# Scan stage of a hybrid encoder layer: two heads at a time, one spreading matmul, projection tiles from the first step

## What was changed

The pairs are reordered so that a step holds two neighbouring heads of one direction, whose outputs go to partitions 0 to 63 and 64 to 127 of one bank; their matmuls alternate. Both parts of the sums lie in one zero-filled tile of 128 partitions, so one matmul spreads them. Eight steps each have one projection tile, the first in step 0; the second half of the tiles goes to another bank. There are six weight buffers for four and four c_grown buffers for two. VectorE adds a projection tile in every odd pair from pair 3, behind the arguments and the mask, and adds the last one behind the loop.

```diff
--- before.py
+++ after.py
@@ -1479,14 +1479,17 @@
     HPG = HEADS // GROUPS
     LATE = 4
     AHEAD = 3
-    WEIGHTS = 4
+    WEIGHTS = 6
+    GROWN = 4
+    STEPS = PAIRS // 2
+    LOW = 32
     Y, SP, BC = 0, 4, 7
 
-    OUT_FROM, OUT_BANK = 3, 3
-
-    SPLIT_AFTER = [OUT_FROM + OUT_STEP * (n + 2) for n in range(OUT_SPLIT)]
+    OUT_BANK = (3, 0)
+
+    SPLIT_AFTER = [9, 13]
     BC_EARLY = (7, 0, 7)
-    X_EARLY, X_LATE = ((1, 0), (2, 0), (3, 0)), ((3, 0), (3, GW), (2, 0))
+    X_EARLY, X_LATE = ((1, 0), (2, 0), (3, 0)), ((1, 0), (1, GW), (2, 0))
     SMALL = 6
 
     ATT = slice(0, D_ATT // P)
@@ -1515,7 +1518,7 @@
             late[name] for name in ("w_raw", "w_hi", "w_lo", "mix_hi", "mix_lo", "x1", "norm2", "ones"))
         ident = sb("ident", [P, P])
         upto = sb("upto", [P, 2, OWN])
-        minus = sb("minus", [H2, H2], F32R)
+        minus = sb("minus", [P, H2], F32R)
         d_skip = sb("d_skip", [P, TILES])
         gain = sb("gain", [P, TILES])
         eps = sb("eps", [P, 1])
@@ -1524,13 +1527,12 @@
         xdt = sb("xdt", [P, 2, NCH, D_SSM])
         neg_cs = sb("neg_cs", [P, NCH, H2])
 
-        cs_hi = sb("cs_hi", [H2, OWN], F32R)
-        cs_lo = sb("cs_lo", [H2, OWN], F32R)
+        cs = sb("cs", [P, OWN], F32R)
         cb = sb("cb", [P, GROUPS, 2, PACKED])
         arg = sb("arg", [P, 2, NCH, CH])
         m = sb("m", [P, WEIGHTS, PACKED])
         grown = sb("grown", [P, 2, OWN])
-        c_grown = sb("c_grown", [P, 2, OWN])
+        c_grown = sb("c_grown", [P, GROWN, OWN])
         y = sb("y", [P, TILES, OWN])
         sq = sb("sq", [P, 2, OWN])
         rstd = sb("rstd", [P, GROUPS, OWN])
@@ -1539,6 +1541,7 @@
         sums_loaded = sem("sums_loaded")
         const_loaded = sem("const_loaded")
         eps_set = sem("eps_set")
+        zeroed = sem("zeroed")
         minus_made = sem("minus_made")
         late_loaded = sem("late_loaded")
         w_loaded = [sem(f"w_loaded{i}") for i in range(W_SLOTS)]
@@ -1586,12 +1589,16 @@
             bank, at = (X_EARLY, X_LATE)[g][c]
             return ps[0:CH, bank, at:at + GW]
 
+        def out_bank(o):
+            return ps[:, OUT_BANK[o // (KD // 2)], 0:OWN]
+
         def bc_bank(g, sc):
             return ps[0:CH, BC_EARLY[sc] if g == 0 else BC, 0:OWN]
 
         def pair(n):
 
-            return n // 2, n % 2, n % 2 * HEADS + n // 2
+            h, d = n // 4 * 2 + n % 2, n // 2 % 2
+            return h, d, d * HEADS + h
 
         block = ctx.enter_context(nc.Block())
 
@@ -1622,7 +1629,7 @@
                 act.wait_ge(arg_made, NCH * (n + 1))
                 wait(act, c_grown_made, n - 1)
                 act.activation(grown[:, n % 2], ps[:, SP + n % AHEAD, 0:OWN], ACT.Exp).then_inc(grown_made, 1)
-                wait(act, y_done, n - WEIGHTS + 1)
+                wait(act, y_done, (n - WEIGHTS) // 2 + 1)
                 for at, sc, first, end in beyond(d):
                     act.activation(m[0:CH, n % WEIGHTS, at:at + end - first], ps[0:CH, SP + n % AHEAD, first:end], ACT.Exp,
                                    bias=neg_cs[0:CH, sc, col:col + 1]).then_inc(spread_read, 1)
@@ -1653,11 +1660,12 @@
             mix_high(ATT)
             w_high(0)
             act.wait_ge(cs_turned, 1)
-            act.copy(cs_hi[:], ps[0:H2, SP, 0:OWN]).then_inc(cs_hi_done, 1)
+            act.wait_ge(zeroed, 2)
+            act.copy(cs[0:H2], ps[0:H2, SP, 0:OWN]).then_inc(cs_hi_done, 1)
             for n in range(PAIRS):
                 exps(n)
-                if n % 2 == 0 and n // 2 + 1 < OUT_STEPS:
-                    w_high(n // 2 + 1)
+                if n % 4 == 0 and n // 4 + 1 < OUT_STEPS:
+                    w_high(n // 4 + 1)
                 if n in SPLIT_AFTER:
                     w_high(OUT_STEPS + SPLIT_AFTER.index(n))
                 if n >= LATE + PER_TILE - 1 and (n - LATE) % PER_TILE == PER_TILE - 1:
@@ -1710,10 +1718,10 @@
             def add_out(o):
                 dve.wait_ge(out_done, o + 1)
                 dve.wait_ge(late_loaded, 32)
-                dve.tensor_tensor(x1[:, o], ps[:, OUT_BANK, 0:OWN], x1[:, o], ALU.add).then_inc(out_added, 1)
+                dve.tensor_tensor(x1[:, o], out_bank(o), x1[:, o], ALU.add).then_inc(out_added, 1)
 
             def gate(j):
-                dve.wait_ge(y_done, PER_TILE * (j + 1))
+                dve.wait_ge(y_done, 2 * (j + 1))
                 dve.scalar_tensor_tensor(y[:, j], conv[:, j], d_skip[:, j:j + 1], ps[:, Y + j, 0:OWN], ALU.mult, ALU.add) \
                    .then_inc(skipped, 1)
                 dve.wait_ge(skipped, j + 1)
@@ -1737,9 +1745,11 @@
             dve.wait_ge(cs_done, 1)
             dve.tensor_scalar(neg_cs[0:CH], ps_cs, -1.0, None, ALU.mult).then_inc(neg_cs_done, 1)
             dve.wait_ge(const_loaded, N_CONST)
-            dve.tensor_scalar(minus[:], ident[0:H2, 0:H2], -1.0, None, ALU.mult).then_inc(minus_made, 1)
+            dve.wait_ge(zeroed, 2)
+            for at in (0, LOW):
+                dve.tensor_scalar(minus[at:at + H2], ident[at:at + H2, at:at + H2], -1.0, None, ALU.mult).then_inc(minus_made, 1)
             dve.wait_ge(cs_hi_done, 1)
-            dve.tensor_tensor(cs_lo[:], ps[0:H2, SP, 0:OWN], cs_hi[:].bitcast(F32), ALU.subtract).then_inc(cs_lo_done, 1)
+            dve.tensor_tensor(cs[LOW:LOW + H2], ps[0:H2, SP, 0:OWN], cs[0:H2].bitcast(F32), ALU.subtract).then_inc(cs_lo_done, 1)
             dve.wait_ge(neg_cs_done, 1)
             mask(0, NCH - 1)
             args(0)
@@ -1755,14 +1765,15 @@
                     args(n + 2)
                 if 1 <= n < 1 + NCH:
                     weigh_x(1, n - 1)
-                if 2 <= n < 2 + NCH:
-                    mask(1, n - 2)
-                if OUT_FROM < n <= OUT_FROM + KD:
-                    add_out(n - OUT_FROM - 1)
+                if 3 <= n < 3 + 2 * NCH and n % 2 == 1:
+                    mask(1, (n - 3) // 2)
+                if n >= 3 and n % 2 == 1:
+                    add_out((n - 3) // 2)
                 if n >= LATE + PER_TILE - 2 and (n - LATE) % PER_TILE == PER_TILE - 2:
                     gate((n - LATE) // PER_TILE)
                 if n == PAIRS - 1:
                     put(0)
+            add_out(KD - 1)
             gate(TILES - 1)
             put(1)
             for j, tile in enumerate(LAST_TILES):
@@ -1780,14 +1791,16 @@
                 pool.wait_ge(w_hi_done, n + 1)
                 pool.tensor_tensor(w_lo[r], w_raw[r], w_hi[r].bitcast(F32), ALU.subtract).then_inc(w_lo_done, 1)
 
+            pool.memset(cs[:].bitcast(F32), 0.0).then_inc(zeroed, 1)
+            pool.memset(minus[:].bitcast(F32), 0.0).then_inc(zeroed, 1)
             mix_low(0, ATT)
             w_low(0)
             for n in range(PAIRS):
                 pool.wait_ge(grown_made, n + 1)
-                wait(pool, y_done, n - 1)
-                pool.tensor_tensor(c_grown[:, n % 2], grown[:, n % 2], conv[:, 6 + n // 2 // HPG], ALU.mult).then_inc(c_grown_made, 1)
-                if n % 2 == 1 and n // 2 + 1 < OUT_STEPS:
-                    w_low(n // 2 + 1)
+                wait(pool, y_done, (n - GROWN) // 2 + 1)
+                pool.tensor_tensor(c_grown[:, n % GROWN], grown[:, n % 2], conv[:, 6 + pair(n)[0] // HPG], ALU.mult).then_inc(c_grown_made, 1)
+                if n % 4 == 1 and n // 4 + 1 < OUT_STEPS:
+                    w_low(n // 4 + 1)
                 if n - 1 in SPLIT_AFTER:
                     w_low(OUT_STEPS + SPLIT_AFTER.index(n - 1))
             mix_low(1, SSM[0])
@@ -1835,21 +1848,23 @@
                 out = ps[:, SP + n % AHEAD, 0:OWN]
                 wait(pe, grown_made, n - AHEAD + 1)
                 wait(pe, spread_read, 2 * (n - AHEAD + 1))
-                pick = minus[:, col:col + 1].broadcast_to([H2, P])
-                pe.matmul(out, pick, cs_hi[:], start=True, stop=False)
-                pe.matmul(out, pick, cs_lo[:], start=False, stop=True).then_inc(spread, 1)
-
-            def weigh(n):
-
-                h, d, _ = pair(n)
-                x = slice(h * HEAD, (h + 1) * HEAD)
-                out = ps[h % 2 * HEAD:(h % 2 + 1) * HEAD, Y + h // 2]
-                pe.wait_ge(c_grown_made, n + 1)
-                pe.matmul(out[:, 0:OWN], state[:, d, x], c_grown[:, n % 2], start=d == 0, stop=False, skip_group_check=True)
-                pe.wait_ge(m_made, n + 1)
-                for k, (at, sc, first, end) in enumerate(parts(d)):
-                    last = pe.matmul(out[:, first:end], xdt[0:CH, d, sc, x], m[0:CH, n % WEIGHTS, at:at + end - first],
-                                     start=False, stop=d == 1 and k == len(parts(d)) - 1, skip_group_check=True)
+                pe.matmul(out, minus[:, col:col + 1].broadcast_to([P, P]), cs[:], start=True, stop=True).then_inc(spread, 1)
+
+            def weigh(p):
+
+                heads = [(*pair(n)[:2], n) for n in (2 * p, 2 * p + 1)]
+                pe.wait_ge(c_grown_made, 2 * (p + 1))
+                for h, d, n in heads:
```

(46 more changed lines are left out.)

## The computation

```python
def ssd_scan(x, dt, A, Bh, Ch):                     # once forward, once backward
    ...
    a_cs = jnp.cumsum(a, axis=-1)
    seg = a_cs[..., :, None] - a_cs[..., None, :]
    Lmat = jnp.exp(jnp.where(tril, seg, -jnp.inf))
    cb = jnp.einsum('bclhn,bcshn->bhcls', Cc, Bc)
    y_diag = jnp.einsum('bhcls,bcshp->bclhp', cb * Lmat, xdt)
    ...
    y_off = jnp.einsum('bclhn,bchpn,bhcl->bclhp', Cc, prev, jnp.exp(a_cs))
    return (y_diag + y_off).reshape(bsz, T, H, P)

def ssd_mixer(...):
    ...
    y = y_f + y_b + D_skip.astype(jnp.float32)[:, None] * xs.astype(jnp.float32)
    g = y.reshape(bsz, T, D_SSM) * jax.nn.silu(z.astype(jnp.float32))
    g = g.reshape(bsz, T, SSM_GROUPS, D_SSM // SSM_GROUPS)
    g = g * lax.rsqrt(jnp.mean(g * g, axis=-1, keepdims=True) + EPS)
    ...
x = x + jnp.concatenate([att, ssm], axis=-1) @ w_out
```

## Where the time went without the edit

| what | value |
|---|---|
| time, median of 3 runs | 837.98 us (836.73 to 838.91) |
| the profiled execution's own time | 830.15 us |
| span of its slowest core (core 4) | 828.4 us |
| spans of the 8 cores | 815.3 to 828.4 us |
| PE, DVE, ACT, POOL busy over the span | 92%, 57%, 41%, 28% |
| scan stage, first weigh matmul to last | 475.06 us to 536.3 us |
| granted TensorE clock at 475 to 480 us | 0.50 |
| granted TensorE clock at 485 to 535 us | 1.00 |

### Profiler output for the unedited kernel

How to read it: one execution, slowest core, us unless ns; L and a number is a source line. 1 busy time by engine, 2 the same in 40 slices (tenths; PEclk the granted TensorE clock), 3 DMA queues, 4 the chain that set the end, 5 groups by cost and what they waited for, 6 DMA issues and landing times. The chain is left out here.

```text
span 828.4 us, 11323 instructions; the slowest of 8 cores (815.3 to 828.4 us)
## 1 busy us (share of the span) xinstructions
PE 759.5 (92%) x4371; PEld 685.6 (83%) x4371; DVE 469.7 (57%) x850; ACT 342.6 (41%) x527; POOL 236.1 (29%) x176
## 2 busy tenths in 40 slices
PE   3969999999979799999998599979999999999996
PEld 2948987766659699999998377679999999999895
DVE  6666320447749776866868675656555455533131
ACT  5346440426535354553453344356343433322120
POOL 3475330025206363844432363200110111000000
PEclk9869999759999989999999589989999999999988
DMA  8712200363136110200000530033444444425642
GB/s 247 219 51 77 78 1 0 89 195 105 51 114 197 44 52 18 70 1 1 2 1 1 164 127 4 1 127 130 151 152 129 135 146 148 126 59 144 151 97 57
DMA packets 27228, 75.79 MB, mean 91 GB/s; under 512 B 4002, under 2 KB 10374, under 8 KB 26536
## 3 DMA queue, kind: packets, MB, share of 16 engines
q1 hardware_dynamic: 27176, 75.08, 29.9%
HBM read 73.66 MB, written 1.40 MB: 91 GB/s over the span
## 5 line engine op out<-in xcount | busy, mean ns | idle before, releaser
L2069 DVE TENSOR_TENSOR first_w_lo<-first_w_raw,first_w_hi 128x1024 fp32r<-128x1024 f32 (+1 forms) x52 | 61.8, 1194 | 98.2 <-ACT first_w_hi L2022 98.2
L1170 DVE SCALAR_TENSOR_TENSOR conv<-r_ps,r_conv_w,conv 128x342 f32<-128x342 f32 x152 | 86.6, 572 | 7.7 <-ACT conv L1069 3.6
L85 PE MATMUL f_ps<-f_x_hi,first_w_hi 128*128 128x342 f32 x264 | 84.7, 321 | 0.0
L86 PE MATMUL f_ps<-f_x_lo,first_w_hi 128*128 128x342 f32 x264 | 84.5, 320 | 0.0
L87 PE MATMUL f_ps<-f_x_hi,first_w_lo 128*128 128x342 f32 x264 | 83.9, 318 | 0.0
L2022 ACT CAST first_w_hi<-first_w_raw 128x1024 fp32r<-128x1024 f32 (+1 forms) x52 | 52.7, 1018 | 63.7 <-DMA first_w_raw<-w_down_dram 32.1
L2137 POOL TENSOR_TENSOR f_hid_lo<-mix,f_hid_hi 128x342 fp32r<-128x342 f32 x22 | 20.3, 925 | 173.3 <-ACT f_hid_hi L2037 173.3
L86 PEld LDWEIGHTS f_ps<-f_x_lo,first_w_hi 128*128 128x128 f32 x264 | 50.0, 189 | 0.1
L87 PEld LDWEIGHTS f_ps<-f_x_hi,first_w_lo 128*128 128x128 f32 x264 | 49.8, 189 | 0.0
L85 PEld LDWEIGHTS f_ps<-f_x_hi,first_w_hi 128*128 128x128 f32 x264 | 49.5, 188 | 0.1
L85 PE MATMUL f_ps<-f_hid_hi,first_w_hi 128*128 128x342 f32 x132 | 44.5, 337 | 5.4 <-DVE first_w_lo L2069 5.4
(11 more groups left out here) (320 smaller groups left out, 2290.9 us busy)
## 6 DMA issues: line engine op xcount, KB each, us to landing
first_w_raw<-w_up_dram SPq DMA_DIRECT2D x33, 512.0 KB, 3.7
first_w_raw<-w_pre_dram SPq DMA_DIRECT2D x16, 512.0 KB, 3.8
first_w_raw<-w_down_dram SPq DMA_DIRECT2D x12, 512.0 KB, 7.0
a_bias<-bias_dram SPq DMA_DIRECT2D x22, 262.7 KB
l_w_raw<-w_up_dram SPq DMA_DIRECT2D x11, 512.0 KB, 3.5
r_x_odd<-x_ring_dram SPq DMA_DIRECT2D x3, 1384.0 KB, 7.1
first_w_raw<-w_ssm_dram SPq DMA_DIRECT2D x8, 512.0 KB, 7.1
first_w_raw<-w_out_dram SPq DMA_DIRECT2D x6, 512.0 KB, 6.4
```

The source lines that it names most:

```text
L85: pe.matmul(out, w_hi, x_hi, start=first, stop=False, skip_group_check=shared)
L86: pe.matmul(out, w_hi, x_lo, start=False, stop=False, skip_group_check=shared)
L1170: dve.scalar_tensor_tensor(conv[:, j], conv_bank(i, j)[:, k:k + OWN], conv_w[:, j, k:k + 1], conv[:, j], ALU.mult, ALU.add).then_inc(tap_s ...
L2069: dve.tensor_tensor(w_lo[r][:, c], w_raw[r][:, c], w_hi[r][:, c].bitcast(F32), ALU.subtract).then_inc(w_lo_done, 1)
```

## A guess before measuring

A chain through VectorE was taken to bound the changed loop: from 489, 50 us of steps, then products, projection and add put the last gate at 543.3 against 536.4, so +7 us: 845 us, range 836 to 856.

## Timing with the edit

Run time went up by 1.1%.

The changed kernel takes 848.64 us (845.61 to 850.1, 4 runs); before took 838.25 us (836.73 to 838.91, 4 runs) beside it. The ratio is 1.0113 with a 95% interval of 1.007 to 1.0155. The change makes the kernel slower by 10 to 15 us. Levels of before differ between the comparisons, so kernels are compared by their ratio to the before beside them and by lengths inside the traces. The ratios are taken over fast executions alone (in the others one die shows a lower clock) and aren't exactly the quotients of the medians.

What follows compares the result with a forecast made beforehand.

Steps and rivals of the forecast that it cites:

- TensorE's own work falls: Scan loop: both heads' products overlap on the column halves; TensorE's work falls to 4.5 us per step of two pairs.
- A chain through VectorE of 7.1 us per step: Scan loop: products, spreads, arguments, add, projection and weights follow one another, 7.1 us per step; masks and gates add about 5.
- The start, with the second weigh near 489 us on before's time scale: Scan stage's beginning: the first step and the low clock around it end near 489 in the old time scale.
- A last step of 9.4 us, held by the norm in ScalarE's list: Last scan step: the first group's norm stands ahead of the last exponentials in ScalarE's queue; about 9.4 us.
- The clock: Scan stage: TensorE idles about 2 us per step, so its clock may also fall, pulling the range up; no size given.
- 50, then 4.3: Scan stage: 5 x 7.1 + 5 + 9.4 = 50; then 1.3 products, 2.1 last projection, 0.9 add before the last gate.

Runs made afterwards that it cites:

- in the second: The changed kernel, unchanged, run and traced once more against other runs of before: 852.36 us, ratio 1.0177 (1.0121 to 1.0233).

## Afterwards

### Why the prediction was right, and where its size was off

The main cause of the outcome is the order of the queues. VectorE makes the arguments of the next pair ahead of the add and the mask for which TensorE's next projection waits, and TensorE issues the second spread only behind that projection. Between the scan stage's first weighted product and its last gate, TensorE was never idle before and is idle 20.6 us in the changed kernel. Shown: with masks and add moved ahead of the arguments, and nothing else, the scan stage fell from 95.8 to 83.6 us (before: 81.4) and the kernel from 1.011 to 1.018 times the time of before to 1.0015; with both spreads also ahead of the projection and the norm behind the last exponentials it reached 0.9854 with the same instructions, heads still side by side.

The forecast was +7 us, 845; measured were +10.4 (848.6) in the first comparison and +15.1 in the second, and +14.4 in the traced stage. That 845 lies so near 848.6 is partly luck of the comparison: the stage grew twice as much as the sum said. Step by step, where a step is two pairs and a projection tile, from one weigh (the weighted products of two heads) to the next:

- **TensorE's own work falls: right.** Two heads on the two column halves took 1.32 us for 20 passes, one head before took 1.27 for 10. TensorE's busy time in the scan stage fell by 11 us at the median core (72.1 to 61.0), although its clock was lower. Since TensorE no longer set the pace, that gain was lost in its waits, 19.3 us for VectorE on the slowest core.
- **A chain through VectorE of 7.1 us per step: right.** The step without mask or gate took 7.25 us, at a clock of 1.00; the step with a mask (0.75) and a gate (1.04) besides, 8.9 by these terms, took 8.95, also at 1.00.
- **The start, with the second weigh near 489 us on before's time scale: right.** Counted from the start of the stage it came at 488.8 to 491.2, 489.2 at the median core. In it lie 3.2 us of the stage's growth: the first weighted product comes 18.0 us into the stage instead of 14.8, as it now waits for two pairs' weights.
- **A last step of 9.4 us, held by the norm in ScalarE's list: right.** It took 9.36 us where the clock was 1.00 (five of eight cores in the second trace of the changed kernel) and 10.9 to 11.1 where it was 0.8. With the norm behind the last exponentials it took 6.55 and 8.1 us.
- **The clock: the mis-sized term.** The sum had TensorE at full speed from the second weigh on and said of the clock only that it "may also fall, which pulls the range up". From the second weigh to the last gate it gave 54.3 us (50, then 4.3). The changed kernel took 61.8 there, at a clock of 0.83; before had 0.94 over the stretch from the first weighted product, the changed kernel 0.83. With TensorE's waits filled by unused matmuls and the order kept, it took 55.6 us on the three cores with a clock of 1.00. So of the 7.5 us by which the forecast fell short, some 6 are the clock. The waits cost twice: once as idle time, and once as slower matmuls.

The traces show what the clock did: 1.00 and 0.50 alternate in the stretch with waits (0.50 at 505 to 510 us, with 2.90 of 5 us busy), while with the better order it was 1.00 from the second weigh to the last on six cores and 0.95 on two. The rule in the Trainium skill (TensorE: Matmul & The Clock Gate, Part 1) is that a hardware gate halves TensorE's clock when the engine hasn't been busy and restores it once it has; the traces agree.

What the timed runs don't settle: the first comparison says +10.4 us, the second a ratio of 1.0177, the stage +14.4. The intervals overlap from 1.0121 to 1.0155.

### What to carry to other kernels

When a step is made to cover two units, check every in-order list again: what used to be issued one unit ahead is now issued with no slack. In a list, what releases another engine's next long operation belongs ahead of what is needed only later; here two operations moved in VectorE's list were worth 12 us, and two spreads moved in TensorE's list together with the norm in ScalarE's another 13, of which the norm alone is worth about 3. Each spread alone was not tried. And price a wait of TensorE at more than its length where the clock falls with it, as it did here: 5 to 6 us on a stretch of 62.

### What the runs showed of the hardware

A VectorE multiply with two inputs in SBUF took 2.97 us instead of 0.86 while GpSimd ran a 2.34 us subtraction. Timeline of the changed kernel, core 7:

```profile
470.18 2.34 POOL L1792 TENSOR_TENSOR first_w_lo<-first_w_raw,first_w_hi 128x1024 fp32r<-128x1024 f32 x1
470.28 2.97 DVE L1716 TENSOR_TENSOR s_m<-s_m,s_cb 114x684 f32<-114x684 f32 x1
```

It ends at 473.25, 0.73 us behind GpSimd's end, so it did nearly all of its work afterwards. These are the weights of pair 1, for which the first weighted products wait (473.30). Before had the same (2.98 against 0.86 on its slowest core), but there pair 0 was already being weighed. The Trainium skill (SBUF — State Buffer, SBUF: two separate sides) describes it as an exclusive lock of a port pair that the two engines share, held for a whole instruction; the trace agrees.
